# A two-layer hybrid decoder step: order of VectorE's short-tile work, RWKV's chunk reads and the output projection's products

### What is the reference?

```python
def step(S, r, w, k, v, a, b):            # RWKV-7, one token
    sa = einsum('bhvk,bhk->bhv', S, a)
    S = S * w + sa[..., None] * b + v[..., None] * k
    return S, einsum('bhvk,bhk->bhv', S, r)

for l in range(2):
    z = rmsnorm(x) @ w_in[l]
    o_dn = delta_group(z_dn)              # then RMS norm per head, gate
    o_rw = rwkv_group(z_rw)               # then GroupNorm per head, bonus, gate
    o_rt = retention_group(z_rt)          # then GroupNorm per head, gate
    x = x + concat([o_dn, o_rw, o_rt]) @ w_out[l]
    x = x + (dense_swiglu if l == 0 else top2_of_8_experts)(rmsnorm(x))
```

### Which lines change?

On VectorE the first levels of the two long tiles and the decode subtraction move ahead of the short tile's keys, and the short tile's masks and first level go into level 1 of RWKV's inverse (`short`). TensorE follows that order. In RWKV's chunk chain, the copy of a tile's values (`copy_av`), DeltaNet's norm and RetNet's outputs no longer stand ahead of the next reads; `XV` gets a function of its own, and RetNet's two output pairs are done apart. In the output projection RWKV's products come before RetNet's, and the four opened banks are kept out of the turn until they are closed. The diff, cut:

```diff
--- before.py
+++ after.py
@@ -83,7 +83,7 @@
 WOUT_LOADS = [(0, 320), (320, 704), (704, 1024)]
 AB_TILE = 11
 RW_K, RT_KS = (3, 4, 5), (6, 7)
-LANES_FIRST = (0, 1, 2, 7)
+LANES_FIRST = (0, 1, 2, 3)
...
+        kept_banks = set()
+
+        def bank_in_turn():
+
+            while next_bank[0] % 8 in kept_banks:
+                next_bank[0] += 1
+            return next_bank[0] % 8
...
-            def inverses(l, y, fillers={}):
...
+            def inverses(l, y, fillers={}, short=lambda: None):
...
                     for t in tiles:
+                        if t == 2:
+                            short()
...
+            def chunk_values(l, t):
+
+                wait(pe, natb_ok, l, t)
+                for k in range(2):
+                    for odd in range(2):
+                        freed(pe, l, 1, "products", t, k, odd)
+                b, full = fill(pe, l, "XV", t)
+                for x, h, odd, p in heads():
+                    for r in halves(t):
+                        i = mm(pe, b[r, h * HD:(h + 1) * HD], products(1, t, 1, x, 1)[r, :], nat[t][r, 2, h, :])
+                i.then_inc(full, 1)
+
...
-            def rt_outputs(l):
+            def rt_outputs(l, some):
                 wait(pe, rtR_ok, l, 7)
                 wait(pe, rtk_ok, l, 2)
                 rs = keys.rearrange("p a b c -> p (a b c)")
-                for p in range(2):
+                for p in some:
...
                 ahead = {}
-                first, rest = [0, 1, 2], [*RT_KS, *RW_K]
+                first, rest = [0, 1, 2], [*RW_K, *RT_KS]
 
                 def go_ahead(t, c, ks):
                     ahead[t, c] = fill(pe, l, "out", t, c)
+                    kept_banks.add(fills[l, "out", t, c][0])
                     out_products(l, t, c, ahead[t, c][0], ks)
 
                 wait(pe, dnn_ok, l, 0)
                 go_ahead(0, 0, first)
+                variances(l, 1, RW_K)
                 go_ahead(1, 0, first)
-                variances(l, 2, RW_K)
+                wait(pe, rtO_ok, l, 1)
+                means(l, RT_KS)
                 go_ahead(2, 0, first)
-                wait(pe, rtn_ok, l, 0)
-                for t in range(3):
-                    out_products(l, t, 0, ahead[t, 0][0], RT_KS)
-                go_ahead(0, 1, first + list(RT_KS))
+                variances(l, 2, RT_KS)
+                go_ahead(0, 1, first)
                 sample_state(l, 1, 0)
                 wait(pe, rec_ok, l, 0)
                 for t in range(3):
-                    out_products(l, t, 0, ahead[t, 0][0], RW_K).then_inc(ahead[t, 0][1], 1)
-                out_products(l, 0, 1, ahead[0, 1][0], RW_K).then_inc(ahead[0, 1][1], 1)
+                    out_products(l, t, 0, ahead[t, 0][0], RW_K)
+                out_products(l, 0, 1, ahead[0, 1][0], RW_K)
+                wait(pe, rtn_ok, l, 0)
+                for t in range(3):
+                    out_products(l, t, 0, ahead[t, 0][0], RT_KS).then_inc(ahead[t, 0][1], 1)
+                out_products(l, 0, 1, ahead[0, 1][0], RT_KS).then_inc(ahead[0, 1][1], 1)
+                kept_banks.clear()
...
+                for t in range(2):
+                    first_level(l, 1, t)
                 rw_products(l, 2)
-                for t in range(3):
-                    first_level(l, 1, t)
                 inverses(l, 1, {1: [lambda: rt_rotated(l)],
                                 3: [lambda: variances(l, 0, range(3)), lambda: sample_state(l, 0, 0), lambda: sample_state(l, 0, 1)],
-                                4: [lambda: sample_state(l, 0, 2)], 5: [lambda: rw_naturals(l, 2)]})
+                                4: [lambda: sample_state(l, 0, 2)], 5: [lambda: rw_naturals(l, 2)]}, lambda: first_level(l, 1, 2))
...
                 rt_weights(l, (0, 1))
+                chunk_values(l, 0)
                 chunk_inputs(l, 1, 0)
...
+                chunk_values(l, 1)
                 chunk_inputs(l, 1, 1)
...
+                rt_outputs(l, (0,))
+                chunk_reads(l, 1, 2)
+                chunk_outputs(l, 1, 2, lambda: chunk_values(l, 2))
                 chunk_inputs(l, 1, 2)
-                chunk_reads(l, 1, 2)
-                chunk_outputs(l, 1, 2, lambda: rt_outputs(l))
-                sample_reads(l, 1, 0)
                 chunk_reads(l, 1, 3)
-                chunk_outputs(l, 1, 3, lambda: sample_reads(l, 1, 1))
+                chunk_outputs(l, 1, 3, lambda: sample_reads(l, 1, 0))
+                sample_reads(l, 1, 1)
+                rt_outputs(l, (1,))
                 sample_turned(l, 1)
-                wait(pe, rtO_ok, l, 1)
-                means(l, RT_KS)
+                rt_sample_state(l)
                 sample_outputs(l, 1)
-                rt_sample_state(l)
...
-            def inverses(l, y, fillers={}):
+            def inverses(l, y, fillers={}, short=lambda: None):
...
+                        if t == 2:
+                            short()
...
-            def rt_summed(l):
-                for p in range(2):
+            def rt_summed(l, some):
+                for p in some:
...
+                first_level(l, 1, 0)
+                sample_turned(l, 0)
+                first_level(l, 1, 1)
                 rw_keys(l, 2)
-                first_level(l, 1, 0)
-                first_level(l, 1, 1)
-                sample_turned(l, 0)
                 sample_outputs(l, 0)
-                rw_tile(l, 2)
-                first_level(l, 1, 2)
+
+                def short_tile():
+                    rw_tile(l, 2)
+                    first_level(l, 1, 2)
+
                 inverses(l, 1, {1: [lambda: rt_turned(l), lambda: dn_squared(l)], 2: [lambda: rt_rotate(l)], 3: [lambda: sample_decays(l, 0)],
-                                4: [lambda: sample_state(l, 0, 0), lambda: sample_state(l, 0, 1), lambda: sample_state(l, 0, 2)]})
+                                4: [lambda: sample_state(l, 0, 0), lambda: sample_state(l, 0, 1), lambda: sample_state(l, 0, 2)]}, short_tile)
...
+                chunk_reads(l, 1, 2)
                 copy_av(l, 2)
-                dn_normed(l)
-                chunk_reads(l, 1, 2)
                 chunk_outputs(l, 1, 2)
-                rt_summed(l)
+                rt_summed(l, (0,))
                 chunk_reads(l, 1, 3)
                 chunk_outputs(l, 1, 3)
+                dn_normed(l)
                 sample_turned(l, 1)
-                deviations(l, RT_KS)
+                rt_summed(l, (1,))
+                rt_state(l)
                 sample_outputs(l, 1)
                 rw_deviations(l)
-                rt_state(l)
+                deviations(l, RT_KS)
+                rw_normed(l)
                 rt_normed(l)
-                rw_normed(l)
...
+                prompt_chunk(l, 1, 2)
                 chunk_inputs(l, 1, 2)
-                prompt_chunk(l, 1, 2)
                 sample_reads(l, 1, 0)
+                prompt_chunk(l, 1, 3)
                 sample_reads(l, 1, 1)
-                prompt_chunk(l, 1, 3)
+                head_roots(l, RW_K, GROUP_EPS)
                 head_roots(l, RT_KS, GROUP_EPS)
-                head_roots(l, RW_K, GROUP_EPS)
```

More of the change, by code:

```diff
@@ L514, in trunk @@
         next_bank = [0]
+        kept_banks = set()
[3 more added lines that the diff above has]
+            return next_bank[0] % 8
         def fill(pe, *key):
-            b = next_bank[0] % 8
+            b = bank_in_turn()
             turn = len([1 for v in fills.values() if v[0] == b])
@@ L867, in chunk_inputs @@
                 freed(pe, l, y, "XT", t, LEVELS[t] - 1)
[L868 to L878, removed]
+                if not y:
                     for name in ("dnk", "dnv"):
@@ L1087, in out_products @@
                     else:
-                        i = mm(pe, bank[0:n, 0:c1 - c0], OT[:, k, t0:t0 + n], w[:, k, :], start=k == 0, stop=k == RW_K[-1])
+                        i = mm(pe, bank[0:n, 0:c1 - c0], OT[:, k, t0:t0 + n], w[:, k, :], start=k == 0, stop=k == RT_KS[-1])
                 return i
@@ L1381, in _ @@
                 chunk_outputs(l, 1, 1, states_and_cross)
+                rt_outputs(l, (0,))
+                chunk_reads(l, 1, 2)
+                chunk_outputs(l, 1, 2, lambda: chunk_values(l, 2))
                 chunk_inputs(l, 1, 2)
-                chunk_reads(l, 1, 2)
-                chunk_outputs(l, 1, 2, lambda: rt_outputs(l))
-                sample_reads(l, 1, 0)
                 chunk_reads(l, 1, 3)
-                chunk_outputs(l, 1, 3, lambda: sample_reads(l, 1, 1))
+                chunk_outputs(l, 1, 3, lambda: sample_reads(l, 1, 0))
+                sample_reads(l, 1, 1)
+                rt_outputs(l, (1,))
                 sample_turned(l, 1)
-                wait(pe, rtO_ok, l, 1)
-                means(l, RT_KS)
+                rt_sample_state(l)
                 sample_outputs(l, 1)
-                rt_sample_state(l)
-                variances(l, 1, RT_KS)
                 outputs_of_group(pe, l, 1)
@@ L1844, in rt_normed @@
             def rt_normed(l):
```

(4 more changed lines are left out.)

### What does the profiler show before the change?

How to read it: one execution, slowest core, us unless ns; L and a number is a source line. 1 busy time by engine, 2 the same in 40 slices (tenths; PEclk the granted TensorE clock), 3 DMA queues, 4 the chain that set the end, 5 groups by cost and what they waited for, 6 DMA issues and landing times.

```text
span 1847.1 us, 38826 instructions
## 1 busy us (share of the span) xinstructions
PE 1803.9 (98%) x17888; PEld 984.9 (53%) x17888; DVE 469.1 (25%) x1039; ACT 249.6 (14%) x574; POOL 91.6 (5%) x118
## 2 busy tenths in 40 slices
PE   8999899999999999989999999999999999999997
PEld 6778885766665777878563333333333333333332
DVE  2436656100001343664640011011000100100031
ACT  2342222100001144221200000000000000000001
POOL 0000014000000000011300000000000000000000
PEclk9999989999999999997989999999999999999999
DMA  7330022633320432001499999999999999999992
GB/s 247 103 106 3 3 67 89 282 137 137 137 103 17 135 118 73 3 3 68 150 356 387 411 406 415 402 418 414 411 414 404 414 406 422 417 405 419 414 414 92
DMA packets 66665, 453.64 MB, mean 246 GB/s; under 512 B 10208, under 2 KB 37152, under 8 KB 42048
## 3 DMA queue, kind: packets, MB, share of 16 engines
q1 hardware_dynamic: 60704, 431.43, 58.2%
q0 software_dynamic: 5376, 19.49, 2.8%
q10 hardware_dynamic: 416, 0.16, 0.0%
HBM read 441.47 MB, written 9.60 MB: 244 GB/s over the span
## 4 chain that ended last, share of the span: by engine, by line
PE 93%; DVE 5%; ACT 1%; issue 1%; DMA 0%; DVEq 0%; SPq 0%; ACTq 0%
PE bank L544 91%; DVE ring L1426 1%; PE bank L558 1%; DVE work L1426 1%; DVE hT L1426 1%; DMA X<-x_in_dram 0%; DVE X L1426 0%; DVE work L1429 0%; DVE hT L1832 0%; DVE AV L1764 0%; ACT ring L2282 0%; ACT work L2397 0%; ACT L2286 0%; DVE work L2173 0%; ACT work L2546 0%
## 5 line engine op out<-in xcount | busy, mean ns | idle before, releaser
L544 PE MATMUL bank<-ring,hT 128*32 128x512 f32 (+2 forms) x6336 | 625.3, 537 | 0.0
L544 PEld LDWEIGHTS bank<-ring,hT 128*32 128x32 f32 (+1 forms) x6336 | 223.0, 112 | 400.5 <-issue 388.6
L544 PE MATMUL bank<-hT,ring 128*128 128x288 f32 x1632 | 404.2, 407 | 1.5 <-DVEq L1479 1.5
L544 PE MATMUL bank<-ring,work 128*32 128x512 f32 (+4 forms) x3168 | 390.8, 569 | 0.0
L544 PEld LDWEIGHTS bank<-hT,ring 128*128 128x128 f32 x1632 | 308.4, 190 | 98.0 <-issue 13.8
L1426 DVE TENSOR_TENSOR work<-work,bank 128x384 f32<-128x384 f32 (+2 forms) x142 | 77.8, 560 | 763.7 <-ACT work L2519 502.1
L544 PEld LDWEIGHTS bank<-ring,work 128*32 128x32 f32 (+3 forms) x3168 | 129.5, 116 | 238.4 <-issue 235.3
L2519 ACT ACTIVATE work<-bank 128x512 f32<-128x512 f32 (+1 forms) x48 | 26.1, 544 | 549.3 <-PE bank L544 549.3
L544 PE MATMUL bank<-ring 64*64 64x64 f32 (+10 forms) x1152 | 73.2, 276 | 3.1 <-DVE SS L1426 2.7
L2282 ACT ACTIVATE ring<-bank 128x32 f32<-128x32 f32 (+8 forms) x148 | 41.8, 331 | 183.3 <-PE bank L544 158.7
L2124 DVE COPY hT<-bank 128x512 f32<-128x512 f32 x8 | 5.5, 692 | 226.4 <-PE bank L544 226.4
(11 more groups left out here) (257 smaller groups left out, 1064.2 us busy)
## 6 DMA issues: line engine op xcount, KB each, us to landing
ring<-moe_dram SPq DMA_DIRECT2D x168, 2048.0 KB, 11.2
ring<-ffn_dram SPq DMA_DIRECT2D x22, 1536.0 KB, 12.8
ring<-w_in_dram SPq DMA_DIRECT2D x18, 1536.0 KB, 6.3
ring<-w_out_dram SPq DMA_DIRECT2D x2, 1536.0 KB, 6.9
work<-w_out_dram SPq DMA_DIRECT2D x2, 1280.0 KB, 8.7
ring<-w_out_dram SPq DMA_DIRECT2D x2, 1280.0 KB, 10.0
ring<-w_in_dram SPq DMA_DIRECT2D x2, 1152.0 KB, 5.0
C<-consts_dram SPq DMA_DIRECT2D x1, 1912.5 KB, 16.0
```

Source lines behind the costliest of these rows:

```text
L544: return nc.tensor.matmul(out, lhsT, rhs, start=start, stop=stop, skip_group_check=True)
```

### How fast was the old version?

| what | value |
|---|---|
| median of 3 runs | 1852.54 us |
| the profiled execution's own time | 1848.95 us |
| its span | 1847.1 us |
| PE busy | 1803.9 us (98%) |
| DVE busy | 469.1 us (25%) |
| ACT busy | 249.6 us (14%) |
| mean granted clock of TensorE | 0.981 |

### Did it help?

Slower: a run takes 0.53% more time than it did.

The changed kernel took 1863.65 us (median of 4 runs, 1860.14 to 1864.88) where the kernel before, timed beside it, took 1852.26 us: ratio 1.0053, 95% interval 1.0039 to 1.0066. It is slower by about 10 us. Single executions of one kernel spread by up to 20 us here, so the ratios carry the verdicts, and stretches of the trace say where the time is.

A forecast was written before the change was run, and what follows sets the result against it. The prediction took TensorE's in-order matmuls, waiting 5.5 us a layer for VectorE, as the limit where the change acts. Saving 2.3 to 3.8 us a layer, 4.6 to 7.6 us over two, gave 1846.5 us, range 1838 to 1852.

The forecast's parts named there:

- the 3.0 us that VectorE had free: VectorE's idle time before the short tile's keys, waiting for ScalarE's exponentials; about 2.8 us of moved work was to fit.
- TensorE's 5.5 us wait: TensorE's only long wait where the change acts, for VectorE: 5.5 us in each layer, 11.0 in all.
- The new wait: Between TensorE's two long level-1 products and its next work, behind the short tile's masks and first level: 2 to 2.5 us.
- level 1 of the short tile 2.3 to 3.8 us earlier: Gain per layer in RWKV's inverse, depending on whether the old wait's half clock goes; two layers give 4.6 to 7.6 us.
- The wait inside level 1: Strongest way to a slower kernel: half clock enters the inverse, later chunk stretch stays slow longer, 1858 us; slower overall 0.11.
- The other moves gain little: Shorter VectorE chain from second chunk to decode reads saves under 0.5 us a layer; projection does the same products, RetNet last.
- the half clock in the chain: Half clock in the stretch before the output projection, expected to stay; the range allows a shift of a few microseconds.

### Why was the prediction wrong?

The forecast was 1846.5 us, faster by 4.6 to 7.6 us; the kernel took 1863.65 us, 1.0053 of the time before. Two causes of about the same size made it slower: GpSimd, started early, slowed VectorE ahead of RWKV's inverse (about 8.5 us where the first half of the change stood alone), and the new chunk chain and projection lose time by themselves (about 8 us where they stood alone). How GpSimd does it is shown below; the second loss is located in part, and its cause is open. The stretch that was to gain, from the transposes of RWKV's second tile to RetNet's weights, is called the front here. It lost 9.6 us over the two layers (from 45.28 and 45.43 us to 50.22 and 50.06 us), of the 14.1 us by which the profiled execution grew.

- **Main cause of the front's loss: GpSimd, which the forecast left out.** The forecast said that first level 0, the decode subtraction and first level 1 fit into the 3.0 us that VectorE had free ahead of the short tile's keys, so that the keys come when they did. That step failed. The subtraction is also what GpSimd waits for: moved 5.5 us ahead (1.97 us after the transposes of RWKV's second tile instead of 7.43 us), it started GpSimd's four spreads (4.68 us) on top of VectorE's first level 1 and keys. Operations that take 0.56, 0.56 and 0.26 us took 1.42, 1.28 and 1.09 us. From the transposes of RWKV's second tile to the keys' last copy, the kernel before took 5.18 us (204.41 to 209.59) and the changed one 8.16 us (205.84 to 214.00). With GpSimd's spreads held until the keys were made, and only this half of the change in place (first levels, subtraction and short tile; chunk chain and projection as before), the operations returned to 0.56 and 0.26 us, the front from 50.24 and 50.19 us to 44.59 and 45.85 us, and the whole kernel from 1.0028 (1.0003 to 1.0054) to 0.9982 (0.9958 to 1.0007) of the time before. Each ratio is against the kernel before of its own session; the difference, 0.46%, is about 8.5 us, by these intervals 2 to 15 us. In the whole change with the spreads held, the front fell just as far (44.44 and 45.71 us), but the kernel still took 1.0044 of the time before (1.0014 to 1.0074), which the intervals don't part from the changed kernel: there a gain of the whole time is not shown.
- **Why 3 us of late keys became 5 us a layer.** TensorE's 5.5 us wait was split, not removed: 1.42, 1.84 and 2.44 us. Behind these waits its clock stood at 0.50 of full, which is the 1.2 GHz level, from 213.3 to 226.9 us (in the kernel before from 210.3 to 217.0 us). The level-1 products of the long tiles began 19.17 us after the transposes (225.01 less 205.84) instead of 16.62 us (221.03 less 204.41), and took 3.86 us instead of 3.01 for 96. A later set of 96 took 4.56 us instead of 3.02, in a short fall of the clock near 247 us. These three make up the 4.94 us of the first layer. The last of them may not be the change's: with the second half of the change alone (chunk chain and projection), whose front has the instructions of the kernel before, one layer shows such a fall too.
- **The new wait was forecast rightly, but not what would be left of the gain.** The forecast expected level 1 of the short tile 2.3 to 3.8 us earlier in each layer, with a new wait of 2 to 2.5 us, and took this gain through to the end. With the spreads held in the first half alone, the level-1 products of the long tiles began 14.14 us after the transposes, 2.48 us earlier than before, and the wait was 2.54 us. But the half clock came again behind the new wait (0.50 from 218.8 to 225.5 us), and these 96 products took 4.80 us instead of 3.01. At the end of the front, 0.69 us of the gain was left in the first layer and none in the second, and the whole kernel gained 0.18%, with an interval that includes none. So without GpSimd too this half shows nothing like the 4.6 to 7.6 us.
- **The wait inside level 1 was a rival, and is not the cause of the loss.** With the short tile's work put back ahead of the inverse and GpSimd left alone, the kernel took 1863.08 us, 1.0071 of the time before, and the front was only 0.92 and 1.37 us shorter than in the changed kernel.
- **"The other moves gain little" was too kind.** The forecast gave them less than 0.5 us a layer and expected the half clock in the chain to stay as it was. That step failed as well: the chunk chain and projection alone, without the first half, took 1856.29 us, 1.0044 of the time before, about 8 us more. Of that, the trace shows TensorE waiting 0.8 us longer per layer in the chain, most of it one wait of 0.86 us for a bank that RetNet's early outputs hold, and 0.4 us longer in the projection. This is 2.4 us of about 8; the rest goes with the clock, which was lower on average in these runs (0.978 against 0.980). The traces show where: half clock that ended inside the chain before (at 285.3 us, the chain at 287.1 us) now reaches into the projection (until 295.2 us in the changed kernel, where the chain ended at 291.8 us). In all twelve layers of the six traces with the new chain, the projection stretch ran at 0.91 to 0.96 and took 37.35 to 38.66 us; in the three traces with the old chain, five of six layers ran it at 1.00 in 34.68 to 35.04 us (the sixth at 0.92 in 37.57 us). What brings this about was not settled. Putting only the projection's order back did not help: the changed kernel rose to 1.0106.

The Trainium skill's page "SBUF — State Buffer", section "Who interferes with whom", states that a VectorE instruction with two SBUF inputs contends with a GpSimd instruction that reads SBUF, that the port pair which the two engines share is an exclusive lock, and that a VectorE instruction with at most one SBUF input (outside the 2-port modes) doesn't contend. The traces agree: while the spreads ran, the operations with two SBUF inputs grew by 0.7 to 0.9 us each; with the spreads held, two masks that read one input from PSUM ran beside them in 1.26 us, as long as in the kernel before without them. By that rule all six operations of the keys that combine two SBUF inputs contend with the spreads. The trace of the kernel before showed the price before the change was made: the two operations of the short tile's first level, with two SBUF inputs, took 1.54 us beside the spreads there and 0.71 us without them in the changed kernel, and the forecast had put them at about 0.3 us each.

### What carries over to other kernels?

Before an operation is moved ahead, list everyone who waits on its semaphore, not only the engine that the move is for: a third engine may start with it and slow the operations that come next. The trace of before can show the price: look for the same shape beside that engine and without it. Where a side engine has slack (in the kernel before, GpSimd's spreads started at 212.46 us and TensorE first read them at 233.41 us), hold it with a wait on the end of the critical work rather than let the first release start it. Where a wait is moved, count what runs at the lower clock behind the new one: here that took back most of what the move gained. Where a buffer is handed out in turn, an early producer with a late consumer takes a bank away from the chain: check who gets the bank eight turns on.

### What did the runs show of the hardware?

- Equal instruction lists got different clocks. With the second half of the change alone (chunk chain and projection), the stretch from the transposes of RWKV's second tile to RetNet's weights has the instructions of the kernel before, and has the same 6.95 us of idle time; yet in one layer it took 47.53 us at a granted clock of 0.86 and in the other 45.38 us at 0.92. Over whole executions of the kernel before, those with a mean clock of 0.987 spanned 1836.6 to 1838.6 us, and those with 0.974 spanned 1854.7 to 1856.8 us. A change of 5 us in such a kernel can't be read from a few runs.
- About the same idle time, spread over more waits, went with a lower clock. From the transposes of RWKV's second tile to RetNet's weights TensorE idled 6.95 us before, 5.5 us of it in one piece, at a mean clock of 0.92; in the changed kernel it idled 7.59 us, the longest piece 2.44 us, at 0.83 (in the second layer 6.95 us at 0.92 and 7.59 us at 0.86). That the spread of the waits is the reason is not shown: the stretch with the waits of the kernel before ran once at 0.86, as said above.
